# Norm products moved one group ahead, squares of the second half summed on TensorE, and later loads at the start of a four-layer diffusion trunk

### What does this kernel compute?

```
h = rms_norm(x, g) * (1 + scale) + shift
x = x + gate * mixer(h)          # layers 0, 2: differential attention; 1, 3: neighbourhood attention
h = rms_norm(x, g2) * (1 + scale2) + shift2
x = x + gate2 * (square(relu(h @ w1)) @ w2)
```

### What was edited?

- Start: SyncE issues the rotary tables only when the third slab of weights has landed, and the second half of x only when the second slab of q and k weights has landed. VectorE multiplies the tables behind the first half's products (item `tabx`), where it did so ahead of everything before.
- `nap` is split: a new item `ntw` is VectorE's product, and it stands one product, mostly one group, ahead of ScalarE's modulation.
- The squares of the second half ahead of the MLP (`by_te`) go straight to TensorE, eight row sums in PSUM each one group behind their square, where GpSimd had added them. They use the four bf16 buffers that layer 0 used before. The last row sum stands behind `f1` group 1, where it stood behind group 2.
- Layer 0's squares of the second half are made by GpSimd, not ScalarE. Its first block of q and k holds no v groups now, the third block holds two. The loads of the cached keys and values come two groups later.

```diff
+def by_te(l, w, hf):
+    return (l, w) == (0, 0) or (w == 1 and hf == 1)
...
 def late_norm(l, w, start):
-    got = {start: sq(l, w, 7, 1), start + 1: [("nsq", l, w, 1, 7), ("nrs", l, w, 1)]}
-    for i in range(4):
-        got[start + 2 + i] = [("nap", l, w, 2 * i, 1), ("nap", l, w, 2 * i + 1, 1)]
+    got = {start: sq(l, w, 7, 1), start + 1: [("nsq", l, w, 1, 7), ("nrs", l, w, 1), ("ntw", l, w, 0, 1)]}
+    for c in range(8):
+        here = got.setdefault(start + 2 + c // 2, [])
+        here += ([("ntw", l, w, c + 1, 1)] if c < 7 else []) + [("nap", l, w, c, 1)]
...
-    nv = [...] if is_na(l) else [2, 2, 2, 2, 2, 2, 0, 4] if l else [2, 2, 0, 2, 2, 4, 0, 4]
+    nv = [...] if is_na(l) else [2, 2, 2, 2, 2, 2, 0, 4] if l else [0, 2, 2, 2, 2, 4, 0, 4]
...
-    extra = {7 + i: [("nsa", l, 0, 2 * i, 1), ("nsa", l, 0, 2 * i + 1, 1)] for i in range(4)}
-    extra[11] = [("nsq", l, 0, 1, c) for c in range(8)] + [("nrs", l, 0, 1)]
-    for i in range(4):
-        extra[12 + i] = [("nap", l, 0, 2 * i, 1), ("nap", l, 0, 2 * i + 1, 1)]
-    extra[16] = [("ones", l)]
+    extra = {7: [("nsa", l, 0, c, 1) for c in range(8)]}
+    extra[11] = [("nsq", l, 0, 1, c) for c in range(8)] + [("nrs", l, 0, 1), ("ntw", l, 0, 0, 1)]
+    for c in range(8):
+        here = extra.setdefault(12 + c // 2, [])
+        here += ([("ntw", l, 0, c + 1, 1)] if c < 7 else []) + [("nap", l, 0, c, 1)]
+    extra[18] = [("ones", l)]
... o_order
         extra[min(n + 1, 15)] += sq(l, 1, n % 8, n // 8)
+        if 8 <= n < 14:
+            extra[n + 2].append(("nsq", l, 1, 1, n % 8))
     for c in range(8):
-        extra[(10, 11, 12, 12, 13, 14, 14, 15)[c]].append(("nap", l, 1, c, 0))
+        i = (10, 11, 11, 12, 13, 13, 14, 15)[c]
+        extra[i - 1].append(("ntw", l, 1, c, 0))
+        extra[i].append(("nap", l, 1, c, 0))
... mlp_order
-    extra = {2: [("nsq", l, 1, 1, 7), ("nrs", l, 1, 1)]}
+    extra = {0: [("nsq", l, 1, 1, 6)], 1: [("nsq", l, 1, 1, 7), ("nrs", l, 1, 1)]}
     for c in range(8):
-        extra[3 + c] = [("nap", l, 1, c, 1)]
+        extra.setdefault(2 + c, []).append(("ntw", l, 1, c, 1))
+        extra.setdefault(3 + c, []).append(("nap", l, 1, c, 1))
... SyncE
                     if n >= 1:
                         e.wait_ge(add_n, 48)
+                    else:
+                        e.wait_ge(slab_ld[slab_buf["ada", 0, 2]], 16)
                     e.dma_start(out=tab[0], in_=cos_d).then_inc(tab_ld, 16)
                     e.dma_start(out=tab[1], in_=sin_d).then_inc(tab_ld, 16)
                     if n == 0:
-                        e.wait_ge(slab_ld[slab_buf["ada", 0, 2]], 16)
+                        e.wait_ge(slab_ld[slab_buf["qk", 0, 1]], 16 * slab_load["qk", 0, 1])
                         e.dma_start(out=xT[:, :, half(1)], in_=x_d[:, :, half(1)]).then_inc(x_ld[1], 16)
... GpSimd
-                elif kind == "nad" and by_pool(it[1], it[2], it[4]):
-                    ...
+                elif kind == "nsa" and it[1:3] + it[4:] == (0, 0, 1):
+                    c = it[3]
+                    if c == 0:
+                        e.wait_ge(x_ld[1], 16)
+                    src = xT[:, c, half(1)]
+                    ...
+                    e.tensor_tensor(out=nsq_slot(*it[1:]), in0=src, in1=src, op=ALU.mult).then_inc(n_sqp, 1)
```

More of the change, by code:

```diff
@@ L166, in mlp_order @@
     elif l + 1 < DEPTH:
-        out.append(("tab", l + 1))
+        out += [("tab", l + 1), ("tabx", l + 1)]
     for g, (m, hf) in enumerate(F2_ORDER):
@@ L177, in mlp_order @@
                     out.append(("nrs", l + 1, 0, 0))
-                    out += [("nap", l + 1, 0, c, 0) for c in range(8)]
+                    for c in range(8):
+                        out += norm(l + 1, 0, c, 0)
             if l + 1 == DEPTH and q == 3:
@@ L188, in whole_order @@
             for c in range(8):
-                out += sq(0, 0, c, 0)
+                out += sq(0, 0, c, 0) + [("nsq", 0, 0, 0, c)]
             out.append(("nrs", 0, 0, 0))
         out += [("adh", 0, s), ("ada", 0, s)]
-    out += [("modd", 0, 0)] + [("nap", 0, 0, c, 0) for c in range(8)]
+    out += [("ntw", 0, 0, 0, 0), ("ntw", 0, 0, 1, 0), ("modd", 0, 0)]
+    for c in range(8):
+        out += ([("ntw", 0, 0, c, 0)] if c > 1 else []) + [("nap", 0, 0, c, 0)]
+    out.append(("tabx", 0))
     for l in range(DEPTH):
@@ L293, in build_program @@
             kth[it[1:]] = len(kth)
-    def by_pool(l, w, hf):
-        return w == 1 and hf == 1
     adds = [it[1:] for it in order if it[0] == "nad"]
     add_nth = {a: k for k, a in enumerate(adds)}
-    adp_nth = {a: k for k, a in enumerate(a for a in adds if by_pool(a[0], a[1], a[3]))}
-    adv_nth = {a: k for k, a in enumerate(a for a in adds if not by_pool(a[0], a[1], a[3]))}
+    act_sq = {it[1:]: k for k, it in enumerate(i for i in order if i[0] == "nsa" and i[1:3] + i[4:] != (0, 0, 1))}
     def f2_n(l, m, hf):
@@ L690, in pe_program @@
                             e.wait_ge(ed_c, 48 * (l // 2 + 1))
-                    first = True
-                    if (l, w) == (0, 0):
-                        e.wait_ge(n_sq, nth["nsa", l, w, c, hf] + 1)
-                        first = c == 0
-                    elif by_pool(l, w, hf):
-                        e.wait_ge(n_adp, adp_nth[l, w, 7, hf] + 1)
-                    else:
-                        e.wait_ge(n_ad, adv_nth[l, w, 7, hf] + 1)
-                    e.matmul(bank(4 + hf), onesb[:], nsq_slot(l, w, c, hf), start=first, stop=c == 7).then_inc(n_mm, 1)
+                    if (l, w, hf) == (0, 0, 1):
+                        e.wait_ge(n_sqp, c + 1)
+                    elif by_te(l, w, hf):
+                        e.wait_ge(n_sq, act_sq[l, w, c, hf] + 1)
+                    else:
+                        e.wait_ge(n_ad, add_nth[l, w, 7, hf] + 1)
+                    e.matmul(bank(4 + hf), onesb[:], nsq_slot(l, w, c, hf), start=c == 0 or not by_te(l, w, hf),
+                             stop=c == 7).then_inc(n_mm, 1)
                 elif kind == "qk":
@@ L928, in act_program @@
                 kind, n = it[0], nth[it]
-                if kind == "nsa":
+                if kind == "nsa" and it[1:3] + it[4:] != (0, 0, 1):
                     l, w, c, hf = it[1:]
@@ L938, in act_program @@
                         e.wait_ge(f2_dve, f2_n(l - 1, c, hf) + 1)
-                    if (l, w, hf) == (0, 0, 0) and c >= 4:
-                        e.wait_ge(n_mm, c - 3)
-                    if (l, w) != (0, 0):
-                        if c == 0:
-                            e.wait_ge(n_tw, count("nap", it))
-                        elif add_nth[it[1:]] >= 2:
-                            wait_added(e, add_nth[it[1:]] - 2)
-                    src = xT[:, c, half(hf)]
-                    if (l, w, hf) == (0, 0, 1) and c >= 4:
-                        src = src.rearrange("p (b n) -> p b n", b=2)
-                    e.activation(out=nsq_slot(*it[1:]), in_=src, func=AF.Square).then_inc(n_sq, 1)
+                    if by_te(l, w, hf):
+                        if c >= 4:
+                            e.wait_ge(n_mm, nth["nsq", l, w, hf, c - 4] + 1)
+                    elif c == 0:
+                        e.wait_ge(n_tw, count("ntw", it))
+                    elif add_nth[it[1:]] >= 2:
+                        l2, w2, c2, hf2 = adds[add_nth[it[1:]] - 2]
+                        if c2 == 7:
+                            e.wait_ge(n_mm, nth["nsq", l2, w2, hf2, 7] + 1)
+                        else:
+                            e.wait_ge(n_ad, add_nth[it[1:]] - 1)
+                    e.activation(out=nsq_slot(l, w, c, hf), in_=xT[:, c, half(hf)], func=AF.Square).then_inc(n_sq, 1)
                 elif kind == "nrs":
@@ L1069, in dve_program @@
                                            op0=ALU.add, op1=ALU.mult).then_inc(modv_ok, 1)
-                elif kind == "nap":
+                elif kind == "ntw":
                     l, w, c, hf = it[1:]
```

40 lines of the change are left out of this document (13 added, 27 removed).

### Where does the old version spend its time?

How to read it: one execution, slowest core, us unless ns; L and a number is a source line. 1 busy time by engine, 2 the same in 40 slices (tenths; PEclk the granted TensorE clock), 3 DMA queues, 4 the chain that set the end, 5 groups by cost and what they waited for, 6 DMA issues and landing times.

```text
span 2175.5 us, 36934 instructions; the slowest of 8 cores (2162.5 to 2175.5 us)
## 1 busy us (share of the span) xinstructions
PE 1950.7 (90%) x13280; PEld 971.3 (45%) x13280; DVE 980.0 (45%) x1477; ACT 1110.4 (51%) x1620; POOL 332.0 (15%) x441
## 2 busy tenths in 40 slices
PE   0878999899999788899998899988999987898999
PEld 0334666344443354344443366644444334543444
DVE  0575555633132366633137845564312326754311
ACT  0676998532036676532037789943302667743300
POOL 0243111100014200100014411120000430010000
PEclk9888999999999877999999999999999996789999
DMA  9557755266448752277444685534743865223451
GB/s 176 119 99 161 139 107 99 39 112 121 78 75 159 171 168 98 39 116 117 78 86 105 151 157 106 99 59 82 132 78 70 151 159 193 98 40 71 74 109 57
DMA packets 63242, 236.48 MB, mean 109 GB/s; under 512 B 18400, under 2 KB 18528, under 8 KB 40544
## 3 DMA queue, kind: packets, MB, share of 16 engines
q0 software_dynamic: 34160, 155.29, 42.5%
q1 hardware_dynamic: 28912, 78.84, 10.6%
...
## 4 chain that ended last, share of the span: by engine, by line
PE 66%; ACT 12%; DVE 8%; issue 8%; DMA 3%; another core or an unknown queue 2%; SPq 0%; DVEq 0%; POOL 0%; ACTq 0%
PE ps L917 20%; PE ps L903 18%; PE ps L707 7%; ACT work L999 6%; PE ps L770 4%; PE ps L714 3%; PE ps L891 3%; PE ps L857 3%; DVE tw L1074 3%; PE ps L752 2%; DMA nk<-work 2%; PE ps L675 1%; DVE vst L1187 1%; ACT hT L960 1%
## 5 line engine op out<-in xcount | busy, mean ns | idle before, releaser
L903 PE MATMUL ps<-hT,slab 128*128 128x512 bf16 x2048 | 465.1, 388 | 37.4 <-ACT hT L960 35.9
L917 PE MATMUL ps<-work,slab 128*128 128x512 bf16 x2048 | 443.2, 379 | 0.0
L903 PEld LDWEIGHTS ps<-hT,slab 128*128 128x128 bf16 x2048 | 202.9, 100 | 292.6 <-issue 66.2
L999 ACT ACTIVATE work<-ps 128x1024 bf16<-128x1024 f32 x320 | 305.2, 1023 | 27.5 <-PE ps L752 25.4
L917 PEld LDWEIGHTS ps<-work,slab 128*128 128x128 bf16 x2048 | 200.4, 98 | 241.6
L707 PE MATMUL ps<-hT,slab 128*128 128x512 bf16 x1024 | 260.1, 395 | 28.8 <-ACT hT L960 28.1
L770 PE MATMUL ps<-work 128*128 128x129 bf16 x2560 | 206.0, 223 | 3.1 <-issue 2.3
L949 ACT ACTIVATE sqs<-xT_sb 128x512 bf16<-128x512 f32 x98 | 60.9, 625 | 257.2 <-DVE xT_sb L1223 226.0
L1223 DVE SCALAR_TENSOR_TENSOR xT_sb<-ps,modT,xT_sb 128x512 f32<-128x512 f32 x64 | 48.0, 751 | 303.9 <-PE ps L917 303.9
L770 PEld LDWEIGHTS ps<-work 128*128 128x128 bf16 x2560 | 148.9, 98 | 76.3 <-issue 69.0
L707 PEld LDWEIGHTS ps<-hT,slab 128*128 128x128 bf16 x1024 | 102.8, 100 | 165.1 <-issue 54.2
...
## 6 DMA issues: line engine op xcount, KB each, us to landing
slab<-w_fc POOLq DMA_DIRECT2D x64, 1024.0 KB, 9.0
slab<-w_ada POOLq DMA_DIRECT2D x48, 1024.0 KB, 9.6
slab<-w_qk POOLq DMA_DIRECT2D x16, 1024.0 KB, 10.0
...
tabs<-bias SPq DMA_DIRECT2D x16, 1024.0 KB, 5.8
hT<-bias SPq DMA_DIRECT2D x16, 1024.0 KB, 6.0
slab<-w_v POOLq DMA_DIRECT2D x8, 1024.0 KB, 10.8
```

The costliest lines, as they stand in the source:

```text
L903: ins = e.matmul(bank(n % 4), slab(it)[:, kc * 512 + (f % 4) * 128:kc * 512 + (f % 4) * 128 + 128], h3[:, kc, half(hf)], start=kc == 0, st ...
L917: ins = e.matmul(bank(g % 4), slab(it)[:, kc * 128:(kc + 1) * 128], h1T[:, kc, half(hf)], start=kc == 0, stop=kc == 31)
L999: e.activation(out=PT[n % 160 % 6], in_=ps[:, 1024 * (n % 2):1024 * (n % 2) + 1024], func=AF.Exp, scale=0.125)._wait_ge(sd_mm, n + 1).then ...
```

### How long did it take before?

| | us |
|---|---|
| time before, median of 3 runs | 2174.59 (2173.62 to 2197.83) |
| the profiled execution's own time | 2177.05 |
| its span, slowest core (core 0) | 2175.5 |
| spans of the 8 cores | 2162.5 to 2175.5 |
| TensorE busy in the span | 1950.7 (90%) |
| ScalarE busy | 1110.4 (51%) |
| VectorE busy | 980.0 (45%) |
| GpSimd busy | 332.0 (15%) |
| granted TensorE clock, mean of core 0 | 0.939 |

### Faster or slower?

Run time went down by 3.3%.

The changed kernel takes **2109.14 us** (median of 4 runs, 2105.75 to 2110.58) against 2175.48 us for the kernel before in the same session (2173.62 to 2197.83): a ratio of 0.967, 95% interval 0.9606 to 0.9734, so it is faster. A second session gave 2108.74 us and 0.9676 (0.9653 to 0.9699). The forecast was 2103, range 2080 to 2136.

What follows compares the result with a forecast made beforehand. The prediction took TensorE as the bound: its own queue plus waits and half-clock stretches. Terms 48 + 19 + 4.5 = 71.5 off the profiled 2177.05 gave 2105.5, less 2.5: 2103 us, range 2080 to 2136.

Steps and rivals of the forecast that it cites:

- MLP norm: Output projection group 10 to the end of f1: three losses removed, 12 us a layer, 48 over four layers.
- The third loss: f1's second half: products a group ahead let TensorE set the pace, and group 12 no longer waits; 7.2 us a layer.
- After the change, GpSimd is out of the chain: Ahead of f1 group 0: without GpSimd, the group's last matmul comes at 407.8 instead of 409.65, gain 1.9 us.
- the first two gains: Start of f1: group 0's last matmul earlier, 1.9 us, and the following 17 matmuls at the upper clock level, 2.8 us.
- Start and second half: Kernel start and layer 0's second-half norm: first modulation at 55.0, last at 109.5 instead of 128.8; gain 19 us together.
- What is late next is x itself: Layer 0's second half: x lands at 83.5, GpSimd's eight squares take 9.3 us, row sums end at 93.2.
- The rule: Layer 0's second half: VectorE passes with two SBUF inputs contend with GpSimd's squares; at worst 5 us later, forecast 2108.
- Projections: Projections of layers 1 to 3: products ahead of modulations save 1.5 us a layer, 4.5 in all, bounds 0 and 9.
- Edits at nothing: Layer 0: loading cached keys and values two groups later and moving v groups from block one to three costs nothing.
- Row sums hold TensorE: Rival, MLP norm: TensorE waits at eight row sums a layer and the clock falls; 2231 us, chance 0.03.
- Turns stay: Rival, f1: relu's or the product buffers keep the 2.65 us pace, only 5 us a layer gained; 2131, chance 0.12.
- Given back: Rival: slab loads or the stores of keys take back what TensorE gains; 2160 us, chance 0.06.

Runs made afterwards that it cites:

- e1: Changed kernel with GpSimd's adds of the second MLP half's squares kept, one row sum behind f1 group 2, products still ahead: 2112.85 us, ratio 0.970.
- e2: Changed kernel with each product of the MLP norm directly ahead of its modulation again, row sums on TensorE as changed: 2140.50 us, ratio 0.9827.
- e4: Changed kernel with the rotary tables loaded at the very start and scaled ahead of the conditioning adds, as before: 2117.55 us, ratio 0.9728.
- e5: Changed kernel with x's second half issued behind the first q/k slab, and GpSimd's squares of it behind group 5 instead of 7: 2107.75 us, ratio 0.9686.
- e6: Changed kernel with layer 0's second-half squares on ScalarE, two behind each of groups 7 to 10, instead of GpSimd: 2104.16 us, ratio 0.967.
- e3: Changed kernel with second-half products in the projections of layers 1 to 3 directly ahead of their modulations again: 2117.53 us, ratio 0.9717.
- e7: Changed kernel with layer 0's loads of cached keys and values behind projection group 28 instead of 18: 2108.09 us, ratio 0.968.
- e10: Changed kernel with layer 0's second-half squares on ScalarE and the loads of cached keys and values behind group 14: 2103.41 us, ratio 0.9636.
- e9: Changed kernel with cached keys and values loaded behind group 16 again and layer 0's v groups in blocks 2, 2, 0, 2: 2107.65 us, ratio 0.9656.
- e8: Changed kernel with the row sums of the second MLP half's chunks 0 to 5 one group earlier: 2108.74 and 2108.93 us.

### Why was the prediction right, and where it was not?

The verdict and the range held, and the likeliest case was the one that came. Its steps, on the mean of the cores: 70.1 us at the last mark for a sum of 71.5.

- **MLP norm, 12 a layer, 48.** Measured 12.0 to 12.7 a layer, 49.3 in all, and 126.87 us for a stretch forecast at 126.8. The third loss and the pace are as told. The step that failed is "After the change, GpSimd is out of the chain", and with it the place of the first two gains: e1 keeps the adds, and by moving the products alone it has the full clock, and the last matmul of `f1` group 0 comes 14.2 us behind the start of output group 10, 14.0 in the changed kernel and 16.0 before. The two halves of the change overlap: the products alone (before minus e1) bring 12.2, 10.7, 11.4 and 11.7 us a layer, the row sums alone (before minus e2) some 4.
- **Start and second half, 19.** Measured 19.2, and 10 of it by the tables alone (e4). First modulation 53.70 for 55.0. x came at 58.31 + 19.2 = 77.5, not 83.5, and it did not matter. The step "What is late next is x itself" failed: neither x nor GpSimd is late next. TensorE ended its last group ahead of the row sums at 85.9, and then waits for ScalarE's and VectorE's chain of head norms, with x and the squares earlier (e5) and with the squares on ScalarE (e6) as well. The bracket in the earlier trace rows had named this chain: L977, the releaser of the 4.09 us, is the head norm's read and not a square. Two errors met, x 6 us too late and this chain left out, and the row sums ended at 94.3 instead of 93.2: that 19.2 came for 19 is in this part luck. The tables were not covered by 6 us either; VectorE waited 0.68 for them.
- **The rule.** The VectorE pass with two SBUF inputs took up to 1.52 us beside GpSimd's squares, 0.68 elsewhere. By the Trainium skill, page "SBUF — State Buffer", section "Who interferes with whom", these two contend for SBUF; the trace agrees. Its forecast of up to 5 us later is not seen: without GpSimd (e6) the same mark is 0.6 us earlier.
- **Projections, 4.5.** e3 prices the products there at 9.4, the upper bound; of the marks, what is left in layers 1 to 3 beside the MLP is 42.3 - (12.2 + 12.0 + 12.7) = 5.4. Between them lie 4 us that no run separates.
- **Edits at nothing.** This term was wrong: minus 4.0 between the last modulation and attention. The sentence named the one who waits for these loads (attention), and not who shares the DMA engines with them: the `w_v` slab landed 17.6 us after its issue, and 10.9 before. The first of these loads was issued 16 us ahead of the slab before, and 5.6 after. With the loads elsewhere the slab lands in 9.2 (e7) or 8.9 us (e10). e9 gives the 4 back in this stretch, e10 has 3.1 by the loads alone, though at an earlier place than before, and e7 shows that what they free the stores of values claim in part.
- **From cores to the time.** 2103 was worked out on core 0, the slowest before. 3.5 us went to the spread of the cores after; the profiled run lies 1.4 above the median and not 2.5.
- **Rivals.** "Row sums hold TensorE" was priced from a margin of 0.1 us; e8 halves the distance, and one wait of 0.22 us a layer appears. In the trace the chain is 0.75 + 0.63 with 0.2 to 0.4 of handovers, 1.7 us, since ScalarE's modulations stand behind the square and not ahead. "Turns stay" is e2's kernel: 2140 where the prediction said 2131. "Given back" came true for 4 us in one place.
